# Order of the probability scaling and the score maximum on VectorE in the third attention

**Trace summary.** How to read it: one execution, slowest core, us unless ns; L and a number is a source line. 1 busy time by engine, 2 the same in 40 slices (tenths; PEclk the granted TensorE clock), 3 DMA queues, 4 the chain that set the end, 5 groups by cost and what they waited for, 6 DMA issues and landing times.

```text
span 1307.9 us, 24156 instructions
## 1 busy us (share of the span) xinstructions
PE 1261.0 (96%) x8884; PEld 1091.0 (83%) x8884; DVE 883.4 (68%) x1394; ACT 693.6 (53%) x1249; POOL 360.7 (28%) x375
## 2 busy tenths in 40 slices
PE   6999999999999999999999999999999999999996
PEld 5877899999999877898999999888855699987666
DVE  7768688667669895568966667853277548453774
ACT  5554445445467777535544447644377515413672
POOL 5932135343411140053343441011012320000022
PEclk9999999999999999999999999999999999999999
DMA  8565147565644442154756664322200364522100
GB/s 310 171 218 195 64 157 249 207 241 210 223 162 162 160 145 98 49 189 141 256 205 241 226 209 154 122 94 97 88 10 1 70 173 140 167 97 81 49 1 33
DMA packets 50092, 191.74 MB, mean 147 GB/s; under 512 B 5681, under 2 KB 5825, under 8 KB 47697
## 3 DMA queue, kind: packets, MB, share of 16 engines
q1 hardware_dynamic: 43488, 158.58, 35.9%
q0 software_dynamic: 6224, 31.63, 7.0%
q10 hardware_dynamic: 288, 0.27, 0.1%
HBM read 189.41 MB, written 1.05 MB: 146 GB/s over the span
## 4 chain that ended last, share of the span: by engine, by line
PE 79%; DVE 11%; ACT 5%; issue 2%; DMA 1%; POOL 1%; DVEq 0%; ACTq 0%; SPq 0%; POOLq 0%
PE G L427 14%; PE G L429 13%; PE G L428 13%; PE A L427 6%; PE A L429 6%; PE A L428 6%; DVE WL L1148 3%; PE R L654 2%; PE R L573 2%; PE G L1025 2%; ACT WH L1873 2%; PE R L427 2%; PE R L429 2%; PE R L428 2%; PE R L561 1%
## 5 line engine op out<-in xcount | busy, mean ns | idle before, releaser
L1148 DVE TENSOR_TENSOR WL<-RAW,WH 128x1024 fp32r<-128x1024 f32 x295 | 379.9, 1294 | 292.2 <-ACT WH L1873 291.9
L1873 ACT ACTIVATE WH<-RAW 128x1024 fp32r<-128x1024 f32 x295 | 310.5, 1056 | 408.4 <-PE G L429 299.7
L427 PE MATMUL G<-XH,WH 128*128 128x256 f32 (+1 forms) x1336 | 400.0, 299 | 7.0 <-DVE WL L1148 3.7
L428 PE MATMUL G<-XL,WH 128*128 128x256 f32 (+1 forms) x1336 | 395.0, 296 | 0.0
L429 PE MATMUL G<-XH,WL 128*128 128x256 f32 (+1 forms) x1336 | 394.9, 296 | 0.0
L427 PEld LDWEIGHTS G<-XH,WH 128*128 128x128 f32 x1336 | 255.4, 191 | 30.1 <-issue 22.8
L428 PEld LDWEIGHTS G<-XL,WH 128*128 128x128 f32 x1336 | 255.6, 191 | 6.3
L429 PEld LDWEIGHTS G<-XH,WL 128*128 128x128 f32 x1336 | 255.5, 191 | 6.3
L427 PE MATMUL A<-HH,WH 128*128 128x256 f32 x352 | 99.8, 283 | 0.8 <-DVE HL L1527 0.8
L428 PE MATMUL A<-HL,WH 128*128 128x256 f32 x352 | 99.6, 283 | 0.0
L429 PE MATMUL A<-HH,WL 128*128 128x256 f32 x352 | 99.5, 283 | 0.0
(11 more groups left out here) (354 smaller groups left out, 2360.6 us busy)
## 6 DMA issues: line engine op xcount, KB each, us to landing
RAW<-in_wst SPq DMA_DIRECT2D x295, 512.0 KB, 3.3
M<-in_wmod POOLq DMA_DIRECT2D x16, 1024.0 KB, 6.0
M<-in_wmod POOLq DMA_DIRECT2D x16, 512.0 KB, 6.6
B<-in_rpb POOLq DMA_DIRECT2D x4, 1024.0 KB, 12.0
H<-in_x_t SPq DMA_DIRECT2D x2, 512.0 KB, 6.5
M<-in_x_tok SPq DMA_DIRECT2D x1, 1024.0 KB, 12.8
M<-in_ctx_t POOLq DMA_DIRECT2D x1, 1024.0 KB, 5.1
out_y<-M SPq DMA_DIRECT2D x2, 384.0 KB, 2.7
```

What stands on the lines that cost most here:

```text
L427: mm(out, lh, rh, start=start, stop=False, skip_group_check=True)
L428: mm(out, lh, rl, start=False, stop=False, skip_group_check=True)
L1148: v.tensor_tensor(WL[:, slot, :], RAW[:, raw, :], WH[:, slot, :].bitcast(F32), ALU.subtract).then_inc(w_lo, 1)
L1873: act(WH[:, slot, :], RAW[:, raw, :], ACT.Copy).then_inc(w_hi, 1)
```

**Timings so far.**

| What | Before |
|---|---|
| Time, median of 3 | 1307.66 us (1307.05 to 1310.62) |
| The profiled execution's own time | 1309.59 us |
| Its span in the profile | 1307.9 us |
| Mean granted TensorE clock | 0.995 |
| TensorE / VectorE / ScalarE busy, share of the span | 96% / 68% / 53% |
| First and last scores of the third attention (L1016) start | 943.7 / 1024.1 us |
| TensorE busy, 980 to 994 us | 13.59 of 14.00 us |
| VectorE busy, 980 to 994 us | 10.11 of 14.00 us |
| ScalarE busy, 980 to 994 us | 9.85 of 14.00 us |

**Computes.**

```python
k_all = jnp.concatenate([kc, k], axis=1)
v_all = jnp.concatenate([vc, v], axis=1)
def block(qi):
    s = jnp.einsum('bqkgd,bskd->bkgqs', qi, k_all).astype(jnp.float32) * ATTN_SCALE
    p = jax.nn.softmax(s, axis=-1).astype(v_all.dtype)
    return jnp.einsum('bkgqs,bskd->bqkgd', p, v_all)
...
sc = jnp.einsum('bqkgd,bskd->bkgqs', qc, kc).astype(jnp.float32) * ATTN_SCALE
pc = jax.nn.softmax(sc, axis=-1).astype(vc.dtype)
oc = jnp.einsum('bkgqs,bskd->bqkgd', pc, vc).reshape(b, lc, A_WIDTH)
```

**Change tried.** In the third attention, in each iteration whose unit has more key tiles than the unit before it (every even one but the first), VectorE runs the scaling of unit n-1 ahead of the maximum of unit n. The odd iterations and the other three attentions keep their order. The iterations that an earlier call already scaled (`done`) stay as they are.

```diff
--- before.py
+++ after.py
@@ -1217,6 +1217,10 @@
             def attention(s, bias, take_out=None, first=0, last=None, done=0):
                 units = attn_units(s)
                 for n in range(first, len(units) + 4 if last is None else last):
+                    due = max(1, done + 1) <= n <= len(units)
+                    short_ahead = s == "a" and 0 < n < len(units) and units[n - 1][2] < units[n][2]
+                    if due and short_ahead:
+                        scaled(s, n)
                     if n < len(units):
                         a = AU0[s] + n
                         sc = lanes(a, units[n][2])
@@ -1227,7 +1231,7 @@
                             b.then_inc(at_b, 1)
                             dv.wait_ge(at_b, biased[0])
                         v.tensor_reduce(small(80, a, 2), sc, AX, ALU.max, negate=True).then_inc(at_mx, 1)
-                    if max(1, done + 1) <= n <= len(units):
+                    if due and not short_ahead:
                         scaled(s, n)
                     if take_out is not None and n >= 4 and units[n - 4][4]:
                         un = units[n - 4]
```

**Outcome.** Run time stayed within half a per cent, up by 0.13%.

The changed kernel takes 1310.92 us (median of 22, 1308.95 to 1312.98), the kernel before 1308.65 us (median of 22 beside it, 1306.86 to 1311.2). The ratio is 1.0013, 95% interval 1.0007 to 1.0019: slower by about 1.7 us by the ratio (the two medians lie 2.3 us apart), a small difference that is clear of the noise. The measured time lies above the predicted range, and on the other side of the kernel before.

A forecast was written before the change was run, and what follows sets the result against it. The prediction took a VectorE-ScalarE loop to bound the third attention: 4.17 plus 0.75 us a half, 9.84 us a period for 10.01 us, eight times 0.17 us saving 1.4 us; forecast 1306.3 us, range 1303.8 to 1309.3.

The forecast's parts named there:

- a loop of VectorE and ScalarE: Third attention: long maximum, long exponentials, copy, short exponentials, short scaling, next long maximum; 9.84 us a period replaces 10.01 us.
- with 0.75 us for reciprocal and scaling it is 4.92 us for each half: Third attention: 4.17 us from long maximum to end of short exponentials, plus 0.75 us, gives 4.92 us per half.
- The 0.17 us a period: Third attention: gain per period of four units, from 10.01 to 9.84 us; eight times this is 1.4 us.
- eight equal periods: Third attention: the pattern repeats every four units, eight periods of 10.01 us before the change, each gaining 0.17 us.
- The outcome held most likely: Whole kernel: a time within 0.3% of before, chance 0.85; faster by more 0.08, slower by more 0.07.
- The gain that was given back: Shorter half: transposes no longer wait behind the 1.13 us maximum; most of their 0.75 us gain returns through the later maximum.
- The way to a slower kernel that was named: Both halves: short exponentials later behind a copy awaiting transposes, loop 5.3 us, 4.5 us in all, about 1312 us; slower 0.07.

**Why the prediction was wrong.**

The stage works in periods of four units, two long ones (four key tiles) and two short ones (two key tiles). A half period runs from one long maximum, VectorE's reduction of a 128x1024 block, to the next.

**The kernel got slower because VectorE's short scaling now runs while GpSimd runs, and takes twice as long there.** The change moves the reciprocal and the scaling of the short unit ahead of a long maximum. In every second case that is the moment at which GpSimd casts and subtracts the gated output that VectorE has just written. The two scalings of 128x256 then take 1.24 us and not 0.62 us. That half period takes 5.49 us and the other 4.86 us, 10.35 us together against 10.01 us before. With the changed order kept and GpSimd's two operations held back until the scaling was done, the scalings took 0.62 us again, and the ratio to the kernel before went from 1.0013 to 0.9985 (0.9976 to 0.9994). The same hold in the old order gave 0.9999 (0.9990 to 1.0008), so it is the overlap, not GpSimd's place as such.

**What bounds the stage after the change: right.** The prediction said that a loop of VectorE and ScalarE (long maximum, long exponentials, copy, short exponentials, short scaling, next long maximum) would replace the path through TensorE, at 4.92 us a half period. The trace shows TensorE gone from the chain of waits of the periods, and the undisturbed half at 4.86 us.

**The failed step: "with 0.75 us for reciprocal and scaling it is 4.92 us for each half".** That price was read where the scaling stood before, behind a maximum of the same engine and with GpSimd idle, and was charged in both halves. It holds in one (0.73 us from 981.70 to 982.43). In the other it is 1.35 us (986.57 to 987.92), the half is 5.49 us, and the period 10.35 us where 9.84 us was predicted and 10.01 us was there before. The 0.17 us a period that the prediction promised became a loss of 0.34 us.

The profile before held the warning. GpSimd's two operations ran beside the long maximum, exactly where the scaling was to be put, and at the end of the stage the one scaling of 128x256 that met them already took 1.10 us:

```profile
976.55 0.40 POOL L2486 CAST XH<-HRS 128x256 fp32r<-128x256 f32 x1 [1.20 <-DVE HRS L1770]
977.03 0.73 POOL L2488 TENSOR_TENSOR XL<-HRS,XH 128x256 fp32r<-128x256 f32 x1
...
1026.64 0.40 POOL L2486 CAST XH<-HRS 128x256 fp32r<-128x256 f32 x1 [1.21 <-DVE HRS L1770]
1026.94 1.10 DVE L1214 TENSOR_SCALAR ATP<-ATP,SM 128x256 f32<-128x256 f32 x2
1027.12 0.77 POOL L2488 TENSOR_TENSOR XL<-HRS,XH 128x256 fp32r<-128x256 f32 x1
```

**From the period to the stage.** The prediction counted eight equal periods. GpSimd's first cast in the stage starts at 963.22, and six of the fourteen moved scalings are stretched (1.09 to 1.24 us). Counted from the first scores, the gated block written at 965.41 came 0.15 us earlier than its counterpart before (966.05), and the one written at 1027.56 came 1.9 us later (1026.15): six periods of 0.34 us. That is the 1.9 us by which the stage grew. Of the distance between the forecast of 1306.3 us and the measured 1310.92 us, 1.0 us is the starting point: the forecast started from a median of three runs, 1307.66 us, where 22 gave 1308.65 us. The outcome held most likely, a change within 0.3%, did come about, but with the sign turned round.

**The gain that was given back.** The prediction said that the transposes of the short unit would start earlier and that the later maximum would return most of it. That happened: they no longer wait for the scaling (0.8 us before), and ScalarE now waits 1.09 us for the maximum ahead of the long exponentials in the stretched half and 0.47 us in the other. Without the stretch the balance is a gain: with GpSimd held back the period was 9.82 us, close to the 9.84 us foretold. The kernel was then about 2.0 us faster than before by the ratio (0.8 to 3.1 us by its interval) and its stage 1.4 us shorter, where 1.4 us had been forecast.

**The way to a slower kernel that was named: not the one.** It was that the short exponentials would come later, behind a copy that waits for the transposes, for 5.3 us in both halves. One half stayed at 4.86 us; the other lost its time in the scaling. The mechanism exists in small: with GpSimd held back, one half in four was 5.04 and not 4.87 us, as ScalarE's copy there started 0.17 us later, behind the transposes. (The sum given for this way, 4.5 us, should be 4.7 us, eight times the 0.59 us between 10.6 and 10.01 us.)

**Both halves are needed.** With the new order only where VectorE was idle before, the ratio was 1.0001 (0.9992 to 1.0010). With it only where VectorE was busy, 0.9997 (0.9988 to 1.0007), although the pair of scalings took 1.09 us there: the next long maximum then waits for TensorE's scores and not for the short exponentials. So the longer scaling does not cost by itself. Only with both does each half wait for the one before through VectorE and ScalarE alone, and the stretch of the scaling is paid in full: 5.49 less 4.86 us is 0.63 us, and 1.24 less 0.62 us is 0.62 us.

What stays open is whether holding GpSimd back would also make the busy half alone faster, which was not tried.

**What to carry to other kernels.**

When an operation is moved, price it by what will run beside it in its new place, on the other engines too, and not by its duration in the old one. Before VectorE's scaling within SBUF is moved, look in the timeline for GpSimd work in that moment. The maximum read from PSUM was a harmless neighbour here, and one wait that shifted GpSimd beside it turned the same reorder from a loss (1.0013) into a gain (0.9985). The order that made two engines hand every step to each other had no slack, so the 0.62 us added there was paid in every period that had it.

**What the runs showed of the hardware.**

VectorE's scaling of a 128x256 float32 block within SBUF took about 0.35 us alone and 0.895 us behind GpSimd's 0.73 us subtraction. The ends look like waiting and not like sharing: the first scaling (976.41 + 0.42) ended 0.14 us after GpSimd's cast (976.29 + 0.40), and the second, at 977.65, 0.15 us after the subtraction (976.77 + 0.73 = 977.50). GpSimd's own durations stayed at 0.40 us and at 0.72 to 0.77 us. VectorE's long maximum, which reads PSUM, took 1.22 us beside the same two operations and without them.

The Trainium skill, "SBUF — State Buffer", section "Who interferes with whom", states that VectorE's copy, cast and tensor_scalar instructions can enter a mode that takes a second pair of SBUF ports shared with GpSimd, that whoever issues first holds it for the whole instruction while the other fully blocks, and that a reduction on this chip never contends. The trace agrees on the blocking (0.14 and 0.15 us from GpSimd's end to VectorE's) and on the maximum (1.22 us either way). Which of the two was issued first it does not settle for the second scaling, which starts at 976.76 (977.65 less 0.895) where the subtraction starts at 976.77. That the scaling runs in such a mode is an inference from its pace: 512 elements instead of 256 add 0.13 us (0.48 against 0.35 us), while 512 more elements add 0.53 us to the maximum (1.22 against 0.69 us).
